# Sixteen gated attention tiles and eight embedding tiles transposed by DMA in place of TensorE

## The diff under test

The PE transposes of words `t` and `pe`, and the ACT copies after them, are gone, with the banks that they took. SP issues one transposing DMA for each tile, from `ubt` or `pbf` straight to `ubT` or `pT`. What waited for the PE transpose (DVE before it overwrites a buffer, PE before `yb` and `ep`) waits for the DMA's semaphore. DVE waits for the last four before one half sum that is written where `ubt` lies.

```diff
# tensor
-            elif word == "t":
-                bk = fill(little, ("t", n), ubTe, n)
-                w.wait_ge(gat, n // 4 * 8 + n % 4)
-                w.wait_ge(gat, n // 4 * 8 + 4 + n % 4)
-                flip(bk, [ubt[n % 4][:, j * 128:(j + 1) * 128] for j in range(4)], "t", n)
...
-                for t in range(16):
-                    w.wait_ge(ubTe, t)
+                for t in range(12, 16):
+                    w.wait_ge(ubTt[t % 4], t)
...
-            if n % 2 == 1 and 3 <= n // 2 < 11:
-                i = n // 2 - 3
-                bk = fill(every, ("pe", i), pTe, i)
-                w.wait_ge(pcast, i)
-                flip(bk, [pbf[i % 2][:, 0:128], pbf[i % 2][:, 128:256]], "pe", i)
...
-            w.wait_ge(pTe, i)
+            w.wait_ge(pTt[i % 2], i)
# scalar
-            elif word == "t":
-                c0 = n // 4 % 2 * 512 + n % 4 * 128
-                w.wait_ge(mm, "t", n)
-                a.activation(out=ubT[:, n // 8 * 4:n // 8 * 4 + 4, c0:c0 + 128], in_=bank("t", n)[:, :].bitcast(BF16)[:, 0:512].rearrange("p (k t) -> p k t", k=4),
-                             func=AF.Copy).then_inc(ubTe.sem, ubTe.up(n))
...
-            elif 3 <= n // 2 < 11:
-                i = n // 2 - 3
-                w.wait_ge(mm, "pe", i)
-                a.activation(out=pT[:, :, i * 128:(i + 1) * 128], in_=bank("pe", i)[:, :].bitcast(BF16)[:, 0:256].rearrange("p (k t) -> p k t", k=2),
-                             func=AF.Copy).then_inc(pTe.sem, pTe.up(i))
# vector
-                    w.wait_ge(mm, "t", (step - 1) * 4 + i)
+                    w.wait_ge(ubTt[i], (step - 1) * 4 + i)
...
+                if n == 13:
+                    for t in range(12, 16):
+                        w.wait_ge(ubTt[t % 4], t)
...
-                    w.wait_ge(mm, "pe", i - 2)
+                    w.wait_ge(pTt[i % 2], i - 2)
# sync
+        for word, n in WORDS2:
+            if word == "t":
+                c0 = n // 4 % 2 * 512 + n % 4 * 128
+                w.wait_ge(gat, n // 4 * 8 + n % 4)
+                w.wait_ge(gat, n // 4 * 8 + 4 + n % 4)
+                sp.dma_start_transpose(out=ubT[:, n // 8 * 4:n // 8 * 4 + 4, c0:c0 + 128], in_=ubt[n % 4]).then_inc(ubTt[n % 4].sem, ubTt[n % 4].up(n, by=16))
...
-        for i in range(8):
+        for i in range(10):
             if i < 2:
                 w.wait_ge(mm, "post1", 7, 1)
             else:
                 w.wait_ge(pcast, i - 2)
-            sp.dma_start(out=pst[i % 2], in_=p_d[i * 128:(i + 1) * 128, :]).then_inc(ld_p[i % 2].sem, ld_p[i % 2].up(i, by=16))
+                sp.dma_start_transpose(out=pT[:, :, (i - 2) * 128:(i - 1) * 128], in_=pbf[i % 2]).then_inc(pTt[i % 2].sem, pTt[i % 2].up(i - 2, by=16))
+            if i < 8:
+                sp.dma_start(out=pst[i % 2], in_=p_d[i * 128:(i + 1) * 128, :]).then_inc(ld_p[i % 2].sem, ld_p[i % 2].up(i, by=16))
```

More of the change, by code:

```diff
@@ L290, in one_pass @@
     ld_X = [flag(f"ld_X{i}") for i in range(8)]
+    ubTt = [flag(f"turned_ub{j}") for j in range(4)]
+    pTt = [flag(f"turned_p{j}") for j in range(2)]
     spilled = [flag(f"spilled{i}") for i in range(8)]
@@ L311, in one_pass @@
     dfac, kde, ve, og = flag("a_decay"), flag("a_kd"), flag("a_v"), flag("a_og")
-    far, ubTe = flag("a_far"), flag("a_ubT")
+    far = flag("a_far")
     uxe, hale, sig = flag("a_ux"), flag("a_hal"), flag("a_sigmoid")
@@ L315, in one_pass @@
     prs, pn = flag("a_post_rstd"), flag("a_post_stat")
-    sil, pTe = flag("a_silu"), flag("a_pT")
+    sil = flag("a_silu")
     prod = flag("a_product")
```

## The computation

```python
def gla_branch(q, k, v, og, a_lr, w_alpha_up, b_alpha_up, head_gain, w_out):
    ...
    o = o * lax.rsqrt(jnp.mean(o * o, axis=-1, keepdims=True) + EPS) * head_gain.astype(f32)
    o = o.reshape(bsz, seq, MIX_B) * jax.nn.silu(og.astype(f32))
    return o.astype(out_dtype) @ w_out

def reference(x, p, ...):
        proj = h @ w_in[i]
        y_a = short_conv_branch(a_x, a_b, a_c, conv_w[i], w_a_out[i])
        y_b = gla_branch(q, k, v, og, a_lr, w_alpha_up[i], b_alpha_up[i], gla_head_gain, w_b_out[i])
        mix = jax.nn.sigmoid(gate_a) * y_a + jax.nn.sigmoid(gate_b) * y_b
        x = x + rms_norm(mix @ w_mix_out[i], g_post_mix[i])
        h = rms_norm(x, g_pre_ffn[i])
        f = (jax.nn.silu(h @ w_ff_gate[i]) * (h @ w_ff_up[i])) @ w_ff_down[i]
        x = x + rms_norm(f, g_post_ffn[i])
        h = rms_norm(x, g_pre_ple[i])
        e = jax.nn.sigmoid(h @ w_ple_gate[i]) * (p[i] @ w_ple_proj[i])
        x = x + rms_norm(e, g_post_ple[i])
```

## The kernel as it stood

| what | before |
|---|---|
| time, median of 3 runs (lowest to highest) | 1952.23 us (1950.74 to 1952.37) |
| the profiled execution's own time | 1951.39 us |
| its span, slowest core (all cores) | 1949.9 us (1943.3 to 1949.9) |
| granted PE clock, all cores | 0.991 to 0.992 of full |
| PE busy | 1886.4 us, 97% of the span |
| DVE, ACT, POOL busy | 922.8, 578.1, 304.9 us |
| DMA, mean over the span | 100 GB/s |

### One profiled run, no edit

The page is one execution under the profiler, slowest core; times in us unless marked ns, Lnnn a source line. Parts: engine busy times, 40 slices in busy tenths (PEclk is TensorE's granted clock), DMA queues, the critical chain, the costliest instruction groups (busy, mean ns, idle before and its releaser), DMA issues.

```text
span 1949.9 us, 27185 instructions; the slowest of 8 cores (1943.3 to 1949.9 us)
## 1 busy us (share of the span) xinstructions
PE 1886.4 (97%) x9616; PEld 896.6 (46%) x9616; DVE 922.8 (47%) x1424; ACT 578.1 (30%) x1158; POOL 304.9 (16%) x305
## 2 busy tenths in 40 slices
PE   5999999999999999999999999999999999998896
PEld 3644455544444444444444444444444444444342
DVE  5736666534555456316565556556551101115416
ACT  4644545200212221125512222222220101005645
POOL 0010112000112211100022222223221000000233
PEclk9999999999999999999999999999999999999998
DMA  9840222742645574767565546536538455468154
GB/s 241 223 69 1 44 44 39 114 76 33 94 79 87 87 114 83 130 123 195 162 108 87 93 71 114 87 65 108 87 66 131 78 86 80 75 130 180 31 98 173
DMA packets 49936, 194.30 MB, mean 100 GB/s; under 512 B 3435, under 2 KB 4843, under 8 KB 43788
## 3 DMA queue, kind: packets, MB, share of 16 engines
q0 software_dynamic: 38816, 137.44, 43.7%
q1 hardware_dynamic: 10988, 55.13, 8.9%
HBM read 313.20 MB, written 16.78 MB: 169 GB/s over the span
## 4 chain that ended last, share of the span: by engine, by line
PE 91%; DMA 5%; DVE 1%; issue 1%; ACT 1%; DVEq 0%; SPq 0%; ACTq 0%; POOLq 0%
PE bank L383 90%; DMA arena<-xp 2%; DMA arena<-x 1%; PE bank L389 1%; DMA arena<-w_ple 1%; DMA arena<-w_fd 1%; DVE arena L1068 1%; ACT arena L738 0%; DVE arena L1466 0%; DVE arena L1096 0%; DVE arena L1109 0%; DVEq L1716 0%; ACT arena L893 0%; DVE arena L1323 0%; ACT arena L1010 0%
## 5 line engine op out<-in xcount | busy, mean ns | idle before, releaser
L383 PE MATMUL bank<-arena 128*128 128x512 bf16 (+2 forms) x8896 | 1853.1, 369 | 24.9 <-DVE arena L1068 11.9
L383 PEld LDWEIGHTS bank<-arena 128*128 128x128 bf16 (+1 forms) x8896 | 850.3, 98 | 994.7 <-issue 51.2
L1141 DVE TENSOR_TENSOR arena<-arena 128x1024 bf16<-128x1024 bf16 x280 | 191.7, 706 | 71.9 <-PE bank L383 48.9
L843 ACT ACTIVATE arena<-bank 128x512 f32<-128x512 f32 x168 | 100.2, 596 | 354.3 <-PE bank L383 347.9
L879 ACT ACTIVATE arena<-bank 128x512 bf16<-128x512 f32 x64 | 38.1, 595 | 351.8 <-DVE arena L1428 267.1
L1428 DVE TENSOR_TENSOR arena<-bank,arena 128x512 f32<-128x512 f32 x32 | 22.1, 691 | 251.9 <-PE bank L383 251.7
L1663 POOL TENSOR_TENSOR arena<-arena 128x512 f32<-128x512 f32 x56 | 71.9, 1285 | 310.1 <-ACT arena L843 310.0
L1265 DVE TENSOR_TENSOR arena<-bank,arena 128x512 f32<-128x512 f32 x56 | 38.5, 687 | 155.1 <-ACT arena L849 87.0
L1068 DVE TENSOR_TENSOR arena<-bank,arena 128x1024 bf16<-128x1024 bf16 x64 | 74.9, 1215 | 13.3 <-PE bank L389 13.3
L1666 POOL TENSOR_TENSOR arena<-arena 128x512 f32<-128x512 f32 x56 | 71.3, 1274 | 26.7 <-ACT arena L843 25.2
L389 PE MATMUL bank<-arena 128*128 128x128 bf16 x656 | 50.3, 226 | 21.3 <-DVE arena L1096 18.9
(11 more groups left out here) (118 smaller groups left out, 1041.0 us busy)
## 6 DMA issues: line engine op xcount, KB each, us to landing
arena<-w_ffu POOLq DMA_DIRECT2D x44, 1024.0 KB, 9.9
arena<-w_gate POOLq DMA_DIRECT2D x24, 1024.0 KB, 9.8
arena<-w_fd POOLq DMA_DIRECT2D x16, 1408.0 KB, 13.5
arena<-x SPq DMA_DIRECT2D x16, 1024.0 KB, 19.9
arena<-w_conv POOLq DMA_DIRECT2D x8, 1536.0 KB, 13.9
arena<-xp SPq DMA_DIRECT2D x8, 1024.0 KB, 16.2
arena<-w_mix POOLq DMA_DIRECT2D x4, 2048.0 KB, 23.1
x1s<-arena SPq DMA_DIRECT2D x8, 1024.0 KB, 6.2
```

The lines of the kernel that those rows point to most:

```text
L383: ins = pe.matmul(out, lhsT=l, rhs=r, start=(start and j == 0), stop=(stop and j == len(pairs) - 1), skip_group_check=again)
L843: a.activation(out=out, in_=bank(st.tag, n, key)[:, :], func=AF.Copy).then_inc(prod.sem, prod.up(st.tag, n, name))
L1141: v.tensor_tensor(out=slot_of(st, n, m), in0=x, in1=y, op=op).then_inc(wsum.sem, wsum.up(st.tag, n, m))
```

## Expected

The prediction took PE to bound the kernel where the change acts. Removing flips worth 4.4 us from 1952.2 us gave 1947.8 us; with a little allowed for later waits it forecast 1948.0 us, range 1944.5 to 1954.0 us.

## On the chip

New time over old: 0.998, so close to no change.

| | before | after |
|---|---|---|
| time, median of 20 runs each | 1952.18 us | 1948.03 us |
| ratio of after to before, 95% interval | | 0.998 (0.9973 to 0.9987) |
| span, slowest core (all cores) | 1949.9 us (1943.3 to 1949.9) | 1946.2 us (1935.8 to 1946.2) |
| mean span of the 8 cores | 1946.25 us | 1942.25 us |

The kernel became 4.15 us faster by the medians; the interval stands for 2.5 to 5.3 us. Some runs of both kernels took over 1990 us (one die then ran at a lower clock): all medians here and in the experiments count such runs in, and all ratios leave them out.

What follows compares the result with a forecast made beforehand.

Steps and rivals of the forecast that it cites:

- PE bounds both stretches, so what leaves it leaves the span: PE is busy all 172 and 190 us; removing its 24 flips saves 4.4 us, nearly one for one.
- ACT's copies and the banks count for nothing: ACT is busy 74.04 of 172 and 49.56 of 190 us, PE waits for neither copies nor banks: no gain counted.
- The DMAs land before anything needs them: 24 transposing DMAs of 128 KB or 64 KB, results wanted late, engines 0.42 and 0.54 busy: no wait expected.
- the sharp wait: DVE's, before overwriting a `ubt` buffer, first at the gating at 231.19 us; a transfer has at least 13.6 us to land.
- the way to the other side: Transfers over 13.6 us make DVE wait, PE stand: 1 us lost at 12 reuses, about 1960 us; slower by over 0.2%: 0.16.
- The weight loads keep their lead: With the DMA engines 0.42 and 0.54 busy, weight loads were expected to stay ahead of PE despite the transposes; no cost counted.
- The allowance for later waits: A little added to the 1947.8 us sum for what later waits give back, making the forecast 1948.0 us.

## Afterwards

### Why the prediction was right

**PE bounds both stretches, so what leaves it leaves the span.** The prediction summed the time for which flips held PE on the chain of waits: 16 flips of four transposes at 0.22 us and 8 flips of two at 0.11 us, 4.4 us in all. This is the main cause of the gain, and it is shown two ways. Three stretches hold all the flips: from the first to the last gating of the attention, from there to the last product of the convolution, and from the first `hid` product of the up projection to its last `C11` sum. Measured between instructions that both kernels have, they lost 2.91, 0.57 and 0.86 us, together 4.34 us, and the kernel went from 1952.18 to 1948.03 us (ratio 0.9973 to 0.9987). With each flip done twice on PE, banks and copies unchanged, the same stretches grew by 4.49 us and the kernel was slower (ratio 1.0011 to 1.003). With only the embedding flips put back on PE, their own stretch was 0.86 us longer again and the other two stayed as they were.

The size hung on which duration was read. A transposing matmul's record is 219 ns long (median of before), but four in a row move the chain by 0.22 us, 55 ns each: they are pipelined. The records, core 2 of before (duration min/median/max in ns):

```profile
L389 PE MATMUL bank<-arena x656: 216/219/314, 13.8 to 1838.6; 128*128 128x128 bf16 x164
```

By the record's length, 80 transposes would have promised 80 x 0.219 = 17.5 us. The Trainium skill, in "TensorE: Matmul & The Clock Gate", Part 4 (PE-mode transpose), gives about 275 ns for one in a kernel's context, by which the gain would be estimated at 22 us; the trace agrees that one lasts over 200 ns, but in a stream it costs 55 ns, and that is what the change gave back.

**ACT's copies and the banks count for nothing.** The runs bear this out, but only as a remainder. 11 us of ACT's busy time went, and PE had been busy for all of 172 and 190 us where the copies ran. The flips' own 4.4 us leave nothing of the 4.34 us for copies and banks, and with the flips doubled, copies and banks as before, the stretches again moved by the flips' time. No run took out the copies or the banks alone.

**The DMAs land before anything needs them.** No instruction waited, and leaving all 24 out changed the three stretches by 0.09 us. The prediction named the sharp wait rightly: DVE's, before it overwrites the first buffer. It gave the transfer at least 13.6 us and took the engines' mean busy share (0.42) as room. The transfer really had 19.4 us and took 2.5. But it was issued 1.2 us ahead of a weight load of 2.1 MB, which the prediction did not look at; that the order was this one was luck. With every transfer issued twice the same tile went out 1.3 us behind that load; its first transfer alone then took 15.2 to 17.9 us, and DVE waited 2.48 to 3.45 us on all eight cores. Even that did not bring what the prediction named as the way to the other side, a wait at each reuse with 1 us lost at 12 of them: only this one reuse showed a wait, and the gating stretch grew by at most 0.5 us, on six cores by nothing.

**The weight loads keep their lead.** They did, but less comfortably than "the DMA engines have room" suggested. The last three attention transposes, issued from 365.6 us on, met the load of a convolution chunk. The transposes took 23.5 to 36.3 us to land on core 0, and the load issued at 375.5 us took 28.0 us, against 13.2 us before the change and 13.5 us with the transposes left out. POOL issues the following such loads at 397.1 and 418.6 us, each when PE has finished a chunk; so a chunk lasts about 21.5 us, and with three places in the ring a load has about 43 us until PE needs it. 28.0 us fit in with 15 us to spare, and PE waits for no convolution weights in this trace.

**The allowance for later waits.** The prediction added 0.2 us to its sum for what later waits might give back. Nothing in the three stretches called for it; in the rest of the kernel the mean of the cores moved by +0.34 us, which is far below what it varies by from core to core, so it can't be read as a loss.

### What to carry to other kernels

Price a flip by what it adds to the chain of waits, not by the length of its record: here that was 0.22 us for four, a quarter of what the lengths add up to. Moving transposes to a queue that is idle pays just that where PE is the bound and the results are wanted late. Look for the weight load that runs beside each transfer, and not only at the mean share of the DMA engines: here one that was issued ahead of a load landed in 2.5 us, and those issued behind it took 6.8 to 17.9 us. When the expected gain is 0.2% and single cores differ by 10 us, compare stretches between instructions common to both kernels: they showed 0.1 us where the whole time left several us open.

### What the runs showed of the hardware

A transposing DMA of 128 x 512 bf16 from SBUF to SBUF occupied SP's sequencer for 1.22 us in the median (core 0, 1.19 to 12.5 us) and landed in 2.4 us at best. Beside weight loads it slowed, up to 36.3 us, and slowed them. The load issued at about 375 us, core 0 of after:

```profile
L1612 POOL DMA_DIRECT2D arena<-w_conv x1: 772/772/772, 375.5 to 375.5; - x1
...
DMA to landing us min/median/max: 28.0/28.0/28.0
```

and of the kernel without transposes, core 0:

```profile
L1593 POOL DMA_DIRECT2D arena<-w_conv x1: 775/775/775, 374.4 to 374.4; - x1
...
DMA to landing us min/median/max: 13.5/13.5/13.5
```

On all eight cores of after this load took 20.1 to 28.0 us, on all eight without transposes 13.0 to 14.4 us, and with each transpose issued twice, the second after the first had landed, 13.0 to 21.2 us. In the window from 365 to 405 us of core 0, the two queues of after were:

```profile
q0 software_dynamic: 1134, 4.45, 81.7%
q1 hardware_dynamic: 1632, 0.39, 21.5%
```

Three transposes with 0.39 MB, in 1632 packets of 240 bytes, took 21.5% of the engines' time where 4.45 MB of weights took 81.7%: per byte about three times as much. With the instruction queue's 1.3% the shares add up to over 100%, so the packets' times overlap and hold some waiting for each other. "DMA: Bandwidth & Descriptors" in the Trainium skill, section "Issuing engines are not separate DMA queues", says that transfers started by different engines run on the same 16 DMA engines and interleave; the trace agrees: a transfer of SP's and a load of POOL's lengthened each other. Why the transposes that were issued twice hurt the load less was not isolated.
